# The low part of an expert's down weights is cut one expert later

### What does this kernel compute?

```python
hid = silu(rows @ w_gate[e]) * (rows @ w_up[e])      # [128, 256] for a block of 128 rows
y = hid @ w_down[e]                                  # [128, 1024]
out[tokens] += weight * y
```

### Which lines change?

On VectorE, the low part of the down weights of expert `e` is no longer made with that of gate and up, while expert `e - 1` is worked on, but at the beginning of expert `e`, ahead of the gate and up of `e + 1`. Ahead of the first expert only gate and up are cut. The counts of `w_low` keep their order (gate, up, down of an expert). TensorE waits for two of an expert's three counts at its beginning, and for the third ahead of the down product in each block.

```diff
@@ TensorE
-                def one(g, b):
+                def one(g, e, b):
...
                     pe.wait_ge(moved, g + 2)
                     turn()
+                    pe.wait_ge(w_low, 3 * e + 3)
                     down(g, r)
...
-                    pe.wait_ge(w_low, 3 * e + 3)
+                    pe.wait_ge(w_low, 3 * e + 2)
                     pe.sem_inc(w_seen, 1)
                     with pe.Fori(lo, hi) as g:
-                        one(g, b)
+                        one(g, e, b)
@@ VectorE
-                def cut(e, r):
-                    for i, part in enumerate((mo.GATE, mo.UP, mo.DOWN)):
-                        at = r * 6144 + part.start
-                        hi = high_down[:, r * 2048:(r + 1) * 2048] if i == 2 else high[:, (r % 2) * 4096 + part.start:(r % 2) * 4096 + part.stop]
-                        dve.wait_ge(w_high, 3 * e + i + 1)
-                        dve.tensor_tensor(R(low[:, at:at + 2048]), raw[r][:, part], hi, ALU.subtract).then_inc(w_low, 1)
+                def cut(e, r, i):
+                    part = (mo.GATE, mo.UP, mo.DOWN)[i]
+                    at = r * 6144 + part.start
+                    hi = high_down[:, r * 2048:(r + 1) * 2048] if i == 2 else high[:, (r % 2) * 4096 + part.start:(r % 2) * 4096 + part.stop]
+                    dve.wait_ge(w_high, 3 * e + i + 1)
+                    dve.tensor_tensor(R(low[:, at:at + 2048]), raw[r][:, part], hi, ALU.subtract).then_inc(w_low, 1)
...
                 def expert(e, b, ep, last, lo):
+                    cut(e, b, 2)
                     if not last:
-                        cut(e + 1, (b + 1) % 4)
+                        for i in range(2):
+                            cut(e + 1, (b + 1) % 4, i)
...
-                cut(0, 0)
+                for i in range(2):
+                    cut(0, 0, i)
                 take(0, 0)
```

### What did one profiled run look like?

The page is one execution under the profiler, slowest core; times in us unless marked ns, Lnnn a source line. Parts: engine busy times, 40 slices in busy tenths (PEclk is TensorE's granted clock), DMA queues, the critical chain, the costliest instruction groups (busy, mean ns, idle before and its releaser), DMA issues. The chain is left out here.

```text
span 3081.3 us, 39926 instructions
## 1 busy us (share of the span) xinstructions
PE 2685.3 (87%) x12102; PEld 1952.2 (63%) x12103; DVE 1745.0 (57%) x2591; ACT 1239.8 (40%) x1751; POOL 1132.9 (37%) x1117
## 2 busy tenths in 40 slices
PE   5999989697669999999999958888968999964998
PEld 2455446574257888777878846765745666753776
DVE  3767767654257668678686635545462111545763
ACT  2320124521056567667675624146122111315653
POOL 0860022123545556555564521484120000105443
PEclk8999975797789999999999978989989999976999
DMA  7440010323168789999898755100202111426972
GB/s 256 145 141 1 28 55 1 127 83 147 53 238 287 241 281 309 311 317 300 269 342 282 226 144 155 64 1 3 42 14 62 41 41 32 161 103 221 340 225 41
DMA packets 162929, 472.15 MB, mean 153 GB/s; under 512 B 38636, under 2 KB 67936, under 8 KB 142072
## 3 DMA queue, kind: packets, MB, share of 16 engines
q1 hardware_dynamic: 116864, 359.29, 31.4%
q0 software_dynamic: 44416, 107.17, 14.6%
q10 hardware_dynamic: 1544, 4.33, 0.3%
HBM read 419.82 MB, written 95.81 MB: 167 GB/s over the span
## 5 line engine op out<-in xcount | busy, mean ns | idle before, releaser
L1852 PE MATMUL psum<-moe_high,moe_xg_high 128*128 128x512 f32 x960 | 389.4, 406 | 21.8 <-DVE moe_xg_low L1947 11.8
L1854 PE MATMUL psum<-moe_high,moe_xg_low 128*128 128x512 f32 x960 | 377.6, 393 | 0.0
L1942 DVE TENSOR_TENSOR moe_low<-moe_raw,moe_high 128x2048 fp32r<-128x2048 f32 x160 | 359.6, 2289 | 29.2 <-ACT moe_high L1887 28.4
L1853 PE MATMUL psum<-moe_low,moe_xg_high 128*128 128x512 f32 x960 | 374.7, 390 | 0.0
L1887 ACT ACTIVATE moe_high<-moe_raw 128x2048 fp32r<-128x2048 f32 x160 | 297.8, 1918 | 1.5 <-DMA moe_raw<-in_w_e_up 1.3
L1762 POOL DMA_INDIRECT moe_landing<-moe_rows,moe_ig_now x124 | 232.2, 1873 | 108.0 <-POOL moe_ig_now L1759 96.7
L1839 PE MATMUL psum<-moe_high_down,moe_hid_high 128*128 x488 | 204.1, 418 | 26.3 <-DVE moe_hid_low L1957 26.3
L1852 PEld LDWEIGHTS psum<-moe_high,moe_xg_high 128*128 128x128 f32 x960 | 181.4, 189 | 58.9 <-issue 24.8
L1854 PEld LDWEIGHTS psum<-moe_high,moe_xg_low 128*128 128x128 f32 x960 | 180.5, 188 | 42.9
L1853 PEld LDWEIGHTS psum<-moe_low,moe_xg_high 128*128 128x128 f32 x960 | 181.5, 189 | 35.9
L1899 ACT ACTIVATE moe_y_blk<-psum,row_w 128x1024 f32 x124 | 138.1, 1114 | 140.7 <-PE psum L1841 129.4
(11 more groups left out here) (606 smaller groups left out, 5693.4 us busy)
## 6 DMA issues: line engine op xcount, KB each, us to landing
moe_raw<-in_we_gate SPq DMA_DIRECT2D x64, 1024.0 KB
moe_raw<-in_we_up SPq DMA_DIRECT2D x64, 1024.0 KB
moe_raw<-in_we_down SPq DMA_DIRECT2D x64, 1024.0 KB, 8.8
x<-in_w_ada POOLq DMA_DIRECT2D x16, 1024.0 KB, 5.8
moe_raw<-in_w_e_gate SPq DMA_DIRECT2D x16, 1024.0 KB
moe_raw<-in_w_e_up SPq DMA_DIRECT2D x16, 1024.0 KB
moe_raw<-in_w_e_down SPq DMA_DIRECT2D x16, 1024.0 KB
w_ring<-in_w_in SPq DMA_DIRECT2D x10, 1024.0 KB, 7.4
```

What stands on the lines that cost most here:

```text
L1852: pe.matmul(to, x_hi, R(of_k(w_hi, k)), start=(k == 0), stop=False)
L1853: pe.matmul(to, x_hi, R(of_k(w_lo, k)), start=False, stop=False)
L1854: last = pe.matmul(to, x_lo, R(of_k(w_hi, k)), start=False, stop=(k == KD - 1))
L1942: dve.tensor_tensor(R(low[:, at:at + 2048]), raw[r][:, part], hi, ALU.subtract).then_inc(w_low, 1)
```

### What were the times without the change?

| what | value |
|---|---|
| median of three runs | 3059.13 us (3056.44 to 3059.87) |
| the profiled execution | 3083.0 us, its span 3081.3 us |
| TensorE matmul, busy | 2685.3 us, 87% of the span |
| VectorE, busy | 1745.0 us, 57% |
| ScalarE, busy | 1239.8 us, 40% |
| GpSimd, busy | 1132.9 us, 37% |
| granted TensorE clock, mean | 0.921 of full speed |

### Faster or slower?

New time over old: 0.9897, so faster.

The changed kernel took 3027.64 us (median of 4 runs, 3025.12 to 3028.76) against 3059.24 us of the kernel before in the same comparison: a ratio of 0.9897, with a 95% interval of 0.988 to 0.9914. That is 31.6 us less.

The account below looks back on a forecast made before the run. In the expert stages TensorE was taken as nearly always at work, VectorE almost as busy. Steady 16 us plus stage starts 4 us gave 20 us off: 3040 us, range 3027 to 3055 us.

Parts of the forecast that it names:

- The mechanism: Expert stages: the down cut, its input an expert old, fills VectorE's 28.4 us idle, cutting TensorE's 26.3 us wait by 16.
- The start of each stage: Both stage starts: without the 2.28 us down cut ahead, the first take starts up to 2.28 us sooner, about 4 us.
- The doubt that ScalarE's cuts might come last there: Stage starts: ScalarE's own cuts may then come last, so about 4 us counted for up to 2.28 us, twice.
- The steady term: TensorE's waits for the hidden low part, 0.45 us each: most of each goes, 16 of 26.3 us.
- The way to the other side: TensorE's wait and register arithmetic per block: 0.25 us in each of 120 blocks, 30 us, near 3069 us; slower: 0.04.
- The three cuts end 0.2 to 0.4 us sooner: VectorE, each expert: with the down cut first, filling 0.41 us idle, all three cuts end 0.2 to 0.4 us sooner.

### Why was the prediction right, and where it was too small?

The main cause of the 31.6 us: at 75 changes of expert VectorE stood still ahead of its cuts until ScalarE had made the high part of the next expert's gate, and TensorE later waited for VectorE. The late down cut needs nothing that is still being made, and fills that time. With this idle time put back by one wait, in the otherwise changed kernel, the time was 3055.86 us; without it, 3027.64 us. With all down cuts late as in the change, but behind gate and up, so that VectorE idled 28.8 us, it was 3052.34 us. So filling the idle time is worth some 25 of the 31.6 us, and the start of the two stages most of the rest.

- **The mechanism, that the late down cut fills VectorE's idle time and takes TensorE's waits for the hidden low part away: right.** VectorE's idle time ahead of the cuts went from 29.2 to 0.0 us, and TensorE's wait from 26.3 to 9.7 us. The prediction counted 16 us of it, and the list shows 16.6.
- **The start of each stage, where the low part of the first rows no longer stands behind a down cut, about 4 us: right as a wait.** TensorE's wait for that low part fell from 5.9 to 3.7 us in each stage, 4.4 us in all. The doubt that ScalarE's cuts might come last there was not borne out. It pays in full only where the later cuts move along too. With the first down cut alone moved, VectorE had four cuts ahead of the first hidden low part, TensorE stood 1.10 and 1.46 us for it, and the two stages took 2.8 us less than with TensorE's waits changed alone (the whole kernel 1.9 us). With all down cuts late, but behind gate and up, VectorE had three, and the stages took 4.6 us less.
- **The steady term was mis-sized: 16 us were predicted, and some 24.5 us came** (28.9 us less inside the two expert stages, of which 4.4 us belong to their starts). Two parts were missing from it.
  - About 4 us: a listed idle time is shorter than what a stall costs. One expert's block took 10.05 us before and 9.54 us after, 0.51 us less, where the list showed a wait of 0.45 us. The traces put a matmul at 0.39 us, and the next starts 0.23 us behind its start, so its modelled end covers 0.16 us of a stall; a stall shorter than that leaves no idle time to list. Over the 120 blocks, the time from the first matmul of the turning (the transposes of the next block's rows) to the first of the down product fell from 130.2 to 110.0 us, 20.3 us in all, where the listed idle time ahead of that down product fell by 16.3 us.
  - 3.9 us: the idle time ahead of the first matmul of a block, apart from the waits at the start of the stages, fell from 10.0 to 6.1 us. At four passes of the loop over experts TensorE stood for 1.5 to 1.8 us before, and 0.5 to 0.7 us after. The kernel before and the four experiments, in all of which VectorE kept its idle time, had these four stalls of 1.5 to 1.8 us at the same passes. They are not waits for the cuts, whose counts had been reached. What is long is a load of a block number into a register on TensorE's queue. In each of these five traces the four longest of its 102 loads, of 1.29 to 1.56 us against a median of 0.31 us, began 3.0 to 3.3 us ahead of the four stalled matmuls; after the change the longest load was 0.81 us. What holds this load, and why it became short, is not settled. The loads before and after (minimum, median and maximum in ns):

```profile
L1727 PEldq TENSOR_LOAD <-start x102: 297/310/1550, 866.9 to 3059.8; - x102
```

```profile
L1727 PEldq TENSOR_LOAD <-start x102: 297/308/807, 843.1 to 3005.3; - x102
```

- **The way to the other side, a wait in each block that holds up TensorE by 0.25 us, did not come.** With TensorE's waits changed alone the ratio was 0.9992 (0.9982 to 1.0001).
- **"The three cuts end 0.2 to 0.4 us sooner" was a little low.** The hidden low part, which follows the cuts, starts 0.51 us earlier against the turning: the idle time of 0.41 us, and some 0.08 us by which instructions of VectorE overlap when neither has to wait.

So the forecast of 3040 us was 12.4 us too high: the sum had 20 us, and 31.6 came. Of the missing 11.6 us, 8.5 are the steady term's, 0.4 belong to the starts of the stages, and 2.7 lie outside the stages and are within what the kernels' medians scatter by. The measured 3027.64 us lies 0.6 us inside the lower end of its range (3027 to 3055 us), and with two parts of the gain left out of the sum, that it lies inside is partly luck. The mechanism was right and the steady term, 16 us for some 24.5, too small.

### What carries over to other kernels?

Where an engine that feeds the matmul engine stands still at the head of a round and is waited for at its end, look at what it does first in each round. VectorE was busy for 678 of the 942 us of the first stage, and yet TensorE waited for it at most changes of expert. The rule that worked here: a piece of work whose inputs are an iteration old belongs ahead of one whose inputs are being made at that moment, though the total work is the same. To test such a reason, put the idle time back by one wait and leave all else. And count a removed stall of a pipelined matmul at the period between blocks, not at the idle time in the list.

### What did the runs show of the hardware?

GpSimd's tiny copy of a block's row numbers (128x1) became eleven times longer in the median. The same line in the traces of before and after (minimum, median and maximum in ns):

```profile
L1759 POOL COPY moe_ig_now<-idx x124: 180/186/2469, 856.4 to 3042.8; 128x1 int32 x118, 128x1 int32<-128x1 int32 x6
```

```profile
L1759 POOL COPY moe_ig_now<-idx x124: 177/2064/2075, 831.8 to 2988.3; 128x1 int32 x118, 128x1 int32<-128x1 int32 x6
```

Before, in the expert traced above, it fell into VectorE's gap ahead of the cuts (1305.68 to 1305.86, the first cut at 1305.91). After, a down cut is already running: the copy ends at 1272.83, 0.05 us behind the end of the cut (1270.49 + 2.29). Of the 124 copies 9 took more than 1 us before and 79 after, and each of these 79 began while a cut was running and ended 0.04 to 0.05 us behind that cut's end. With the down cut late but last, and so with the gap, its mean was 339 ns, against 1368 ns after. The Trainium skill, page "SBUF — State Buffer", section "Who interferes with whom", says that a VectorE instruction with two inputs in SBUF contends with a GpSimd instruction that reads SBUF; it calls the shared ports an exclusive lock, and says that the issue order decides who blocks. The trace agrees: a cut is such an instruction, and the copy that comes second ends with it. So the gather of rows is issued later: in this expert it starts 2.48 us behind the block's first matmul (1273.69 against 1271.21), where before it started 0.60 us behind it (1306.73 against 1306.13). GpSimd's busy time rose from 512.3 to 563.8 us in the first stage, and the kernel was faster all the same.

The register load on TensorE's queue took 0.30 us at least and 0.31 us in the median. The Trainium skill, page "DMA: Bandwidth & Descriptors", section "Latency and other measured facts", has a floor of about 600 ns for such a load; here the measured number decides.
